# Exp pass of a stick-breaking attention with three slots of logits: two triangles, two logits, then values

## What was changed

In the Exp pass the logits have three slots (banks 0-1, 2-3, 5-6), and TensorE's order in a group is both triangles, both logits, folds, then the values of two groups before. Background stands in the first two groups alone: in the first the unit that is open is finished, in the second one whole unit is done; banks 5 and 6 are then given to logits, and SSD chunk work has bank 7 alone. The SSD list of the Exp pass begins one step earlier, with the two `diag` steps set apart. In the Softplus pass the budget per block has 120 columns more, and the values of the pass before are taken off it.

```diff
+    def may_open(cur):
+        return pos["u"] < len(units) and order[pos["u"]] < cur + 2
+
+    def close_unit(seq):
+
+        while pos["c"]:
+            bg_one(seq)
+        while pos["zc"]:
+            u = zunits[pos["z"]]
+            one(seq, u, pos["zc"])
+            pos["zc"] += 1
+            if pos["zc"] == u.n:
+                pos["z"] += 1
+                pos["zc"] = 0
...
-        ex = [[], [("expo", c, 0)], [("expo", c, 1), ("attn", c, 0)], [("attn", c, 1), ("diag", c, 0)],
-              [("diaga", c, 0), ("diag", c, 1)], [("diaga", c, 1), ("gate", c, 0), ("nextseg", c, 0)],
+        ex = [[("expo", c, 0)], [("expo", c, 1), ("attn", c, 0)], [("attn", c, 1), ("diag", c, 0)], [("diaga", c, 0)],
+              [("diag", c, 1)], [("diaga", c, 1), ("gate", c, 0), ("nextseg", c, 0)],
...
+        T["b0"] = (0, 2, 5)[k % 3] if T["ph"] else 2 * (k % 2)
+        T["bank_over"] = bank_prev.get(T["b0"])
+        bank_prev[T["b0"]] = T
...
     def folds(seq, n, atleast):
...
-        if len(ready) < atleast and not any(T["closes"] for T in ready):
+        ends = [k for k, T in enumerate(ready) if T["closes"]]
+        if len(ready) < atleast and not ends:
             return
+        if ends:
+            ready = ready[:ends[0] + 1]
...
-        cols = 3 * w - 60
+        cols = 3 * w + 60
+        if posts:
+            cols -= 240 + sum(532 - X["q0"] for X in posts)
...
+                if gi:
+                    free[:0] = [5, 6]
...
         if ph == 1:
-            used = run_micro(S.micro_a, queue.pop(0)) if queue else False
-            if prv[0]["idx"] == 0 and not prv[0]["u"]:
-                bg_step(S.bg_a, grp[0]["hp"], 5 * 512)
-            elif first:
-                pass
-            elif not used:
-                bg_step(S.bg_a, grp[0]["hp"], 1024 if grp[1]["q0"] >= 256 or grp[0]["q0"] >= 256 else 512)
+            run_micro(S.micro_a, queue.pop(0) if queue else [])
+            if first:
+                close_unit(S.bg_c)
+                free[:] = [7]
+            elif prv[0]["first"] and may_open(grp[0]["hp"]):
+                bg_one(S.bg_c)
+                close_unit(S.bg_c)
...
-                if k == 0 and first:
-                    bg_step(S.bg_c, T["hp"], 512)
...
         def slot_wait(T):
-            n = T["n"]
-            if n >= 2:
-                pe.wait_ge(*weighed.at(n - 2))
+            if T["bank_over"] is not None:
+                pe.wait_ge(*weighed.at(T["bank_over"]["n"]))
+            if T["b0"] == 5:
+                take(5, ("logits", T["n"]))
+                take(6, ("logits", T["n"]))
...
+            if S.ph == 1:
+                A_, B_ = S.grp
+                bg(S.bg_c)
+                cum(A_, True)
+                cum(B_, True)
+                qk(A_, False)
+                qk(B_, False)
+                for T in S.folds:
+                    fold_sums(T)
             for T in S.posts:
...
-            if S.ph == 1:
-                A_, B_ = S.grp
-                cum(A_, True)
-                qk(A_, False)
-                bg(S.bg_c)
-                qk(B_, True)
-                for T in S.folds:
-                    fold_sums(T)
-                cum(B_, False)
```

More of the change, by code:

```diff
@@ L243, in plan_attention @@
                     groups.append(tl[k_:k_ + st_])
-    slot_prev, wt_prev = {}, {}
+    slot_prev, wt_prev, bank_prev = {}, {}, {}
     for n, T in enumerate(tasks):
         T["n"] = n
+        k = n - next(m for m in range(n, -1, -1) if m == 0 or tasks[m - 1]["ph"] != T["ph"])
+        T["b0"] = (0, 2, 5)[k % 3] if T["ph"] else 2 * (k % 2)
+        T["bank_over"] = bank_prev.get(T["b0"])
+        bank_prev[T["b0"]] = T
     for n, T in enumerate(tasks):
@@ L272, in folds, with room @@
             seq.append(T)
-    def room(T, folding, m):
+    def room(T, folding, posts, m):
         w = 512 - T["q0"]
-        cols = 3 * w - 60
+        cols = 3 * w + 60
+        if posts:
+            cols -= 240 + sum(532 - X["q0"] for X in posts)
         if folding:
@@ L301, in plan_attention @@
                 if not lists:
-                    ex = ex[1:] + [[("ev", NT - 1, 0)]]
+                    ex = ex + [[("ev", NT - 1, 0)]]
                 queue += ex
@@ L313, in plan_attention @@
         if ph == 1:
-            used = run_micro(S.micro_a, queue.pop(0)) if queue else False
-            if prv[0]["idx"] == 0 and not prv[0]["u"]:
-                bg_step(S.bg_a, grp[0]["hp"], 5 * 512)
-            elif first:
-                pass
-            elif not used:
-                bg_step(S.bg_a, grp[0]["hp"], 1024 if grp[1]["q0"] >= 256 or grp[0]["q0"] >= 256 else 512)
+            run_micro(S.micro_a, queue.pop(0) if queue else [])
[5 more added lines that the diff above has]
+                close_unit(S.bg_c)
+            if first:
+                S.folds += unfolded
+                unfolded.clear()
+            for T in grp:
+                T["first"] = first
+                S.need_qk[T["n"]] = []
+                need(S.need_qk[T["n"]], ("qk", T["hp"], T["Q"], 1))
+                need(S.need_qk[T["n"]], ("qk", T["hp"], T["c"] // 4, 1))
         for T in (groups[gi - 2] if gi >= 2 else []):
@@ L349, in plan_attention @@
             m = queue.pop(0) if queue else []
-            bg_step(S.bg_f, grp[0]["hp"], room(grp[0], S.folds, m) + (512 if first else 0))
+            bg_step(S.bg_f, grp[0]["hp"], room(grp[0], S.folds, S.posts, m) + (512 if first else 0))
             run_micro(S.micro_f, m)
@@ L647, in take @@
             if b in held:
-                pe.wait_ge(*emptied[b].at(held[b]))
+                if held[b][0] == "logits":
+                    pe.wait_ge(*weighed.at(held[b][1]))
+                else:
+                    pe.wait_ge(*emptied[b].at(held[b]))
             held[b] = key
@@ L825, in slot_wait @@
         def slot_wait(T):
-            n = T["n"]
-            if n >= 2:
-                pe.wait_ge(*weighed.at(n - 2))
+            if T["bank_over"] is not None:
[3 more added lines that the diff above has]
+                take(6, ("logits", T["n"]))
         def qk(T, opens):
             hp, q0, c, Q = T["hp"], T["q0"], T["c"], T["Q"]
-            par, b0 = hp % 2, 2 * (T["n"] % 2)
+            par, b0 = hp % 2, T["b0"]
             bg(S.need_qk[T["n"]])
@@ L837, in qk @@
                 pe.wait_ge(*emptied[u.bank].at(u.key))
-            slot_wait(T)
+            if opens:
+                slot_wait(T)
             for a_ in range(2):
@@ L849, in cum @@
             q0 = T["q0"]
-            b0 = 2 * (T["n"] % 2)
+            b0 = T["b0"]
             sap = sp_ap(T)
             X = T["src"]
-            slot_wait(T)
+            if opens:
+                slot_wait(T)
             pe.wait_ge(*weighed.at(X["n"]))
@@ L1117, in scalar @@
                 n, q0 = T["n"], T["q0"]
-                b0 = 2 * (n % 2)
+                b0 = T["b0"]
                 act.wait_ge(*logits.at(n))
@@ L1451, in vector @@
             if S.ph == 1:
-                bg(S.need_qk[S.grp[0]["n"]])
                 bg(S.bg_c)
-                bg(S.need_qk[S.grp[1]["n"]])
+                for T in S.grp:
+                    bg(S.need_qk[T["n"]])
                 folded(S.folds)
@@ L1617, in gpsimd @@
             if S.ph == 1:
-                loads(S.need_qk[S.grp[0]["n"]])
                 loads(S.bg_c)
-                loads(S.need_qk[S.grp[1]["n"]])
+                for T in S.grp:
+                    loads(S.need_qk[T["n"]])
             for T in S.posts:
```

## The computation

```python
logits = jnp.einsum('bqhd,bkhd->bhqk', q[:, q0:kend], k[:, :kend]).astype(jnp.float32) * scale
mask = ki < qi
log_fail = jnp.where(mask, jax.nn.log_sigmoid(-logits), 0.0)
between = lax.cumsum(log_fail, axis=3, reverse=True) - log_fail
w = jnp.where(mask, jnp.exp(jax.nn.log_sigmoid(logits) + between), 0.0)
outs.append(jnp.einsum('bhqk,bkhd->bqhd', w.astype(v.dtype), v[:, :kend]))
```

## The kernel as it stood

| | |
|---|---|
| time, median of 3 runs | 1285.59 us (1285.19 to 1286.16) |
| profiled execution | 1287.24 us, span 1285.7 us |
| busy: PE, ACT, DVE | 1198.1 us (93%), 821.5 us (64%), 723.0 us (56%) |
| one Exp of a full block (L1131, 128x1024) | 895 ns mean |
| idle of ACT before the Exps, and before the softpluses | 67.1 us, 32.9 us |
| idle of PE before the triangle at 613.41 us, ended by an Exp | 0.20 us |
| granted TensorE clock of the cores | 0.987 to 0.992 |

### Its profile

One profiled execution on the slowest core, in us unless ns is written; L12 is line 12 of the kernel. 1 busy time (PEld: TensorE's weight loads), 2 busy tenths in 40 slices (PEclk: granted clock), 3 DMA queues, 4 the chain that ended last, 5 costly groups with the idle time before them and its releaser, 6 DMA issues.

```text
span 1285.7 us, 23756 instructions; the slowest of 8 cores (1279.9 to 1285.7 us)
## 1 busy us (share of the span) xinstructions
PE 1198.1 (93%) x7812; PEld 503.5 (39%) x7812; DVE 723.0 (56%) x1195; ACT 821.5 (64%) x984; POOL 121.9 (9%) x201
## 2 busy tenths in 40 slices
PE   3799999998999999999999999999899799999997
PEld 1444445433343333344333344333234244444443
DVE  2449885565766676577567657656611333232266
ACT  4626772888988888888889888888854112112132
POOL 2300010001000101000000000000021021100023
PEclk9999999999999999999999999999899899999999
DMA  9755549304121323132222221141049445451634
GB/s 237 156 88 94 87 98 211 61 31 90 57 57 51 78 69 55 54 74 54 54 65 66 49 76 58 41 83 57 19 114 239 40 40 58 38 80 17 227 137 161
DMA packets 134822, 110.05 MB, mean 86 GB/s; under 512 B 85936, under 2 KB 115248, under 8 KB 134704
## 3 DMA queue, kind: packets, MB, share of 16 engines
q1 hardware_dynamic: 69920, 84.04, 21.0%
q0 software_dynamic: 64784, 24.48, 17.8%
HBM read 103.94 MB, written 28.44 MB: 103 GB/s over the span
## 4 chain that ended last, share of the span: by engine, by line
PE 76%; ACT 12%; issue 7%; DMA 3%; DVE 1%; POOL 1%; ACTq 0%; DVEq 0%; POOLq 0%; SPq 0%
PE ps L841 11%; PE ps L977 9%; PE ps L860 8%; PE ps L709 7%; PE ps L659 6%; PE ps L705 5%; PE ps L969 5%; PE ps L992 4%; PE ps L911 4%; ACT wtb L1131 4%; PE ps L962 4%; ACT spt L1131 3%; PE ps L673 3%; PE ps L942 3%; PE ps L882 3%
## 5 line engine op out<-in xcount | busy, mean ns | idle before, releaser
L1131 ACT ACTIVATE wtb<-ps 128x1024 bf16<-128x1024 f32 (+2 forms) x320 | 273.7, 895 | 67.1 <-PE ps L841 56.6
L1131 ACT ACTIVATE spt<-ps 128x1024 bf16<-128x1024 f32 (+2 forms) x320 | 274.1, 896 | 32.9 <-PE ps L841 25.7
L841 PE MATMUL ps<-qT,kT 64*128 64x512 bf16 (+3 forms) x1280 | 215.4, 354 | 21.7 <-ACT spt L1131 10.5
L860 PE MATMUL ps<-spt,cb 128*128 128x512 bf16 (+3 forms) x640 | 173.0, 352 | 4.7 <-ACT wtb L1131 3.5
L1158 ACT ACTIVATE gs<-ps,bgate 128x512 f32<-128x512 f32 x64 | 43.9, 687 | 184.8 <-PE ps L977 184.7
L709 PE MATMUL ps<-hT,wst 128*128 128x512 bf16 x512 | 147.4, 382 | 0.0
L1498 DVE TENSOR_TENSOR tt<-ps,gs 128x512 f32<-128x512 f32 x64 | 44.2, 692 | 176.5 <-ACT gs L1158 176.5
L841 PEld LDWEIGHTS ps<-qT,kT 64*128 64x128 bf16 x1280 | 63.1, 93 | 191.6 <-issue 182.6
L977 PE MATMUL ps<-hT,wst 128*128 128x512 bf16 x512 | 117.0, 382 | 0.0
L911 PE MATMUL ps<-wtb,vtok 128*64 128x512 bf16 (+3 forms) x640 | 90.1, 359 | 0.6 <-ACT wtb L1131 0.5
L1256 DVE SCALAR_TENSOR_TENSOR acc<-xraw,convw,acc 128x2048 f32<-128x2048 f32 x36 | 84.6, 2349 | 5.0 <-ACT acc L1034 2.5
(11 more groups left out here) (146 smaller groups left out, 1491.0 us busy)
## 6 DMA issues: line engine op xcount, KB each, us to landing
seg<-cs_rows SPq DMA_DIRECT2D x32, 512.0 KB, 3.8
wst<-w_in POOLq DMA_DIRECT2D x32, 256.0 KB, 5.9
wst<-w_in POOLq DMA_DIRECT2D x5, 1024.0 KB, 12.9
region<-x SPq DMA_DIRECT2D x8, 512.0 KB, 13.2
xmore<-x SPq DMA_DIRECT2D x8, 512.0 KB, 14.0
sz_rows<-zst SPq DMA_DIRECT2D x32, 128.0 KB, 4.2
xs_rows<-xst SPq DMA_DIRECT2D x16, 256.0 KB, 3.2
xsc<-xs_rows SPq DMA_DIRECT2D x16, 256.0 KB, 2.8
```

The costliest lines, as they stand in the source:

```text
L841: ins = e.matmul(ps[b0 + a_][:, q0:512], lhsT=kT[par][pr, c * 128:(c + 1) * 128], rhs=qT[par][pr, Q * 512 + q0:(Q + 1) * 512], start=opens ...
L860: ins = e.matmul(ps[b0 + a_][:, q0:512], lhsT=CB(CI_NEGGE), rhs=sap[:, a_, :], start=opens, stop=not opens, skip_group_check=True)
L1131: e.activation(out=dst, in_=psall[:, b0:b0 + 2, q0:512], func=fn).then_inc(*weighed.up(n))
```

## Measured

Change in run time: -0.48%.

The changed kernel takes 1279.58 us (median of 6 runs, 1279.07 to 1280.5) against 1285.88 us for the kernel before, measured beside it (one of its six runs fell in a slower state of the chip and took 1388.21 us; ratios here are of fast runs alone). The ratio is 0.9952, 95% interval 0.9941 to 0.9963: 6.2 us less. The forecast was 1273 us: the direction was right, the gain is half of the 12.8 us that were forecast.

A forecast was written before the change was run, and what follows sets the result against it. TensorE was taken to bound the Exp passes, then a loop of 2.18 us a group. Savings of 1.3 and 0.5 us less 1.0 us leave 0.8 us in each of 16 passes, 12.8 us: 1273 us, range 1252 to 1288.

The forecast's parts named there:

- the bound: Exp passes before the change: TensorE sets the pace, a full group of two blocks taking 2.39 us, ScalarE waiting 0.45 us.
- the loop: Full groups after the change: hand-over 0.20, second triangle 0.53, logits until next Exp 0.55, Exp 0.90, together 2.18 us.
- the size of the Exp pass's gain: Each of 16 Exp passes was to get 0.8 us shorter, 12.8 us in all.
- six full groups: In each Exp pass, six full groups limited by the new loop save 6 x 0.21 = 1.3 us.
- the small groups at the end: At the end of each Exp pass, the small groups save 0.5 us, by estimate.
- a bigger head: Some six more background matmuls (1.3 us) at each Exp pass's head, partly behind ScalarE's table load, give back 1.0 us.
- the Exp in it: ScalarE's Exp within the loop of a full group, taken as 0.90 us.
- the hand-over: In the loop, the step from the Exp to the second triangle that takes its bank, 0.20 us.
- fewer changes of tile shape: TensorE in Exp passes: three changes per group instead of four, 160 groups x 0.1 = 16 us less.
- the slower outcome: Whole units at the head and one chunk-work bank end each Exp pass 0.3 us later: 1291 us; chance of slower 0.20.

## Review

### Why the prediction was right in direction and wrong in size

**The main cause.** The change is 6.2 us faster (0.9952, interval 0.9941 to 0.9963) because it has three parts, of which two gain and one loses. A batch of folds that ends at the closing fold, made alone, brings a ratio of 0.9953. The Exp pass with three slots, made alone, brings 0.9961. The new budget of background in the Softplus passes gives about 6 us back: with the old budget the changed kernel takes 0.9904, 1275.33 us. The forecast, 12.8 us less, looked at the Exp pass alone.

**Right: the bound, and the loop.** The prediction said that TensorE sets the pace of the Exp pass before, and that after the change a loop does: Exp, second triangle into the same bank, logits, next Exp, 2.18 us a group. The trace has 2.24 us. With 0.2 us of values work taken off TensorE in 72 full groups the pitch stayed at 2.24 us, and the triangle's wait for Exp rose from 11.8 to 21.4 us: TensorE's own work no longer sets these groups. It is close behind, though: by estimate it leaves only about 0.03 us of such a group free.

**Wrong: the size of the Exp pass's gain.** 0.8 us was forecast for each of 16 passes, 12.8 us in all, as 1.3 us from six full groups and 0.5 us from the small groups at the end, less 1.0 us for a bigger head. Made alone, the Exp pass brings a ratio of 0.9961, about 5.0 us. In the Exp pass of one first round, from one table load of ScalarE to the next (24.08 us before, 24.15 us with the whole change, 23.98 us with the Exp pass alone), the terms measured thus:

- Six full groups were to save 1.3 us. They saved 0.95 us (14.13 to 13.18 us), since the loop takes 2.24 us and not 2.18. What was mis-sized is the Exp in it: 0.90 us was the mean given for one Exp of a full block (895 ns), but that mean is of blocks of several widths, and an Exp of 128x1024 alone takes 1.02 us in the kernel before (x224 instructions, 1022 ns mean):

```profile
L1131 ACT ACTIVATE wtb<-ps 128x1024 bf16<-128x1024 f32 x224 | 219.1, 1022 | 38.1 <-PE ps L841 38.1
```

  The 0.20 us taken as the hand-over to the triangle was TensorE's idle time there; from the Exp's end to the triangle it is 0.15 us (1.17 - 1.02). The two errors leave 0.06 us a group.
- The small groups at the end were to save 0.5 us, an estimate from no row, and saved 0.21 us (4.19 to 3.98 us).
- The bigger head was to give back 1.0 us. It gave back 1.06 us with the Exp pass alone (5.76 to 6.82 us) and 1.23 us in the whole change (6.99 us), where the new budget leaves 512 columns more to the head.

The sum is 0.1 us less with the Exp pass alone, and 0.07 us more in the whole change, instead of 0.8 us less: a small difference of larger terms, in which errors of 0.3 us count. Nor are all passes alike. In second rounds the six full groups stand in two runs, and chunk work (`tr`) now stands ahead of the last triangles: in one of them the last Exp pair starts 3.02 us after the one before (2.69 us in the kernel before), and the pass went from 24.48 to 24.33 us. That `tr` is what costs there was not tried.

**Worth little in time: fewer changes of tile shape.** The prediction put 16 us on them as work that TensorE saves, and let the loop bound what comes of it. TensorE's busy time fell by 20 us (1198.1 to 1177.6 us), but a part came back as waits of the triangle for Exps (3.5 us before, 11.8 us after).

**Put at nothing: the fold rule.** A few lines of the diff cut a batch of folds at the fold that closes. Before, the next fold overwrote a bank that VectorE had still to copy: 8 waits, 7.6 us, with up to 1.69 us of ScalarE's idle behind one. The rule alone took the Softplus passes from 328.0 to 321.0 us. The prediction looked at TensorE's longest sum of waits alone, 9.4 us, and passed over the one of 7.6 us, which stood at a line whose batches the diff changes.

**Put at nothing: the budget.** Two changed numbers of the Softplus budget cost about half of what the other two parts bring together. Added to the fold rule they turn 0.9953 into 1.0018; added to the Exp pass they turn 0.9961 into 1.0014; in the whole change they turn 0.9904 into 0.9952. The 16 Softplus passes take 324.7 instead of 321.1 us and the Exp passes 391.9 instead of 388.9 us. By the plan, the first two blocks of most Softplus passes get little or no background, some later blocks get up to 2048 columns at once, and five of the eight first rounds find 7168 columns at the Exp pass's head, where the old budget leaves 6656 (5632 in one of them). The traces agree in one place: TensorE waits 10.1 us for softpluses instead of 4.7 us, and with the Exp pass as before 14.9 instead of 9.4 us. Which of the two numbers costs more, and how the cost divides between starved and overfull blocks, was not tried and stays open.

That the whole change comes out near what the Exp pass brings alone (6.2 and 5.0 us) is luck: a gain not seen and a cost not seen, each about 6 us, cancelled. Being inside the stated range, 1252 to 1288 us, says little: the kernel before lay inside it too, and the slower outcome that the prediction itself described, 1291 us, did not.

### What to carry to other kernels

When a diff has several parts, price each from the wait that it can touch, also the two-line ones: here a gain as large as the one in the change's name, and all of the loss, were in lines that the name hardly speaks of. When an order is made tighter, look for the new loop through the buffers (consumer, producer, consumer) and count its time from start to start over several turns, with durations of the shape that stands in the loop and not of a group that mixes shapes. Here 0.2 us of TensorE's work outside the loop made no difference to the pitch of 2.24 us. A budget tuned for one schedule has to be tuned again, alone, for the next one.

### What the runs showed of the hardware

TensorE's busy time fell by 20 us (1198.1 to 1177.6 us) while the kernel gained 6.2 us. The Trainium skill's page "Trainium Kernel Development and Optimization", section Performance Expectations, calls matmul busy time a bad metric for how close a kernel is to roofline, because matmuls are pipelined; here it was no measure of the gain either.

Two triangles in a row with no change of tile shape between (four matmuls of 512 columns, 613.39 to 614.35 us until the logits start) took 0.96 us. One triangle before a change took 0.54 us in the kernel before (618.35 to 618.89 us) and 0.52 us after (611.59 to 612.11 us): 0.08 to 0.12 us less than twice that. The row, from the timeline of the kernel after:

```profile
613.39 1.03 PE L892 MATMUL ps<-spt,cb 128*128 128x512 bf16 x4
614.35 0.61 PE L872 MATMUL ps<-qT,kT 64*128 64x512 bf16 x4
```

The Trainium skill's page "TensorEngine Tiling (Array Packing)", section Key Properties, states that a change of the tiling mode drains the engine. The trace fits that, with about 0.1 us for one change; that it is a drain is not shown by it.
